# Twelve more gate tiles take high and low activations as one 512-column operand, and VectorE adds the halves

**Profile.** One profiled execution on the slowest core, in us unless ns is written; L12 is line 12 of the kernel. 1 busy time (PEld: TensorE's weight loads), 2 busy tenths in 40 slices (PEclk: granted clock), 3 DMA queues, 4 the chain that ended last, 5 costly groups with the idle time before them and its releaser, 6 DMA issues.

```text
span 1848.4 us, 30888 instructions
## 1 busy us (share of the span) xinstructions
PE 1786.0 (97%) x10814; PEld 1535.7 (83%) x10814; DVE 1272.5 (69%) x2158; ACT 891.5 (48%) x1507; POOL 1001.9 (54%) x431
## 2 busy tenths in 40 slices
PE   5999899998999999999999999999999999999999
PEld 1847579997978887788878799999999988888887
DVE  6586667888548777424433369988999957777776
ACT  3033754445445454433353546665555554555553
POOL 4034146443775543775437778877776654444443
PEclk8999999999999999999999999999999999999999
DMA  8787247886665555543325455544544455555554
GB/s 324 260 302 252 87 145 239 281 278 214 209 204 182 182 193 165 178 159 114 103 92 171 159 173 182 182 163 163 166 160 149 149 184 193 193 192 194 193 193 169
DMA packets 95322, 346.00 MB, mean 187 GB/s; under 512 B 10544, under 2 KB 12032, under 8 KB 94592
## 3 DMA queue, kind: packets, MB, share of 16 engines
q1 hardware_dynamic: 78048, 283.67, 46.1%
q10 hardware_dynamic: 17184, 61.11, 9.5%
HBM read 343.66 MB, written 1.08 MB: 187 GB/s over the span
## 4 chain that ended last, share of the span: by engine, by line
PE 74%; DVE 12%; issue 6%; DMA 3%; POOL 3%; ACT 2%; DVEq 0%; ACTq 0%; POOLq 0%; SPq 0%
PE ps L626 26%; PE ps L561 19%; PE ps L573 6%; PE ps L579 3%; POOL ring_lo L506 3%; PE ps L696 2%; PE ps L782 2%; PE ps L545 2%; PE ps L849 2%; DMA ring<-stream 2%; PE ps L796 2%; PE ps L1014 1%; DVE arena L2812 1%; DVE ps L2809 1%; DMA cst<-consts 1%
## 5 line engine op out<-in xcount | busy, mean ns | idle before, releaser
L506 POOL TENSOR_TENSOR ring_lo<-ring,ring_hi 128x1024 fp32r<-128x1024 f32 x371 | 901.6, 2436 | 659.2 <-ACT ring_hi L500 657.6
L500 ACT ACTIVATE ring_hi<-ring 128x1024 fp32r<-128x1024 f32 x502 | 531.9, 1060 | 515.5 <-DMA ring<-stream 513.7
L561 PE MATMUL ps<-h_span,ring_hi 128*128 128x256 f32 x3168 | 416.2, 284 | 0.0
L561 PEld LDWEIGHTS ps<-h_span,ring_hi 128*128 128x128 f32 x3168 | 396.8, 192 | 5.5 <-issue 3.3
L626 PE MATMUL ps<-ring_hi,e_pair 128*128 128x512 f32 x1024 | 253.7, 389 | 0.8 <-DVE e_pair L2840 0.8
L2840 DVE TENSOR_TENSOR e_pair<-arena,e_pair 128x256 fp32r<-128x256 f32 x128 | 174.6, 1364 | 98.9 <-ACT e_pair L1850 98.2
L626 PEld LDWEIGHTS ps<-ring_hi,e_pair 128*128 128x128 f32 x1024 | 192.1, 188 | 41.0 <-issue 1.2
L561 PE MATMUL ps<-h_span,ring_lo 128*128 128x256 f32 x1584 | 222.4, 283 | 0.3 <-POOL ring_lo L506 0.2
L561 PEld LDWEIGHTS ps<-h_span,ring_lo 128*128 128x128 f32 x1584 | 204.3, 192 | 0.9 <-POOL ring_lo L506 0.9
L506 DVE TENSOR_TENSOR ring_lo<-ring,ring_hi 128x1024 fp32r<-128x1024 f32 x141 | 175.2, 1244 | 40.1 <-ACT ring_hi L500 39.9
L626 PE MATMUL ps<-ring_hi,arena_r 128*128 128x512 f32 x672 | 174.5, 392 | 2.2 <-ACT ring_hi L500 2.2
(11 more groups left out here) (301 smaller groups left out, 2305.4 us busy)
## 6 DMA issues: line engine op xcount, KB each, us to landing
ring<-stream SPq DMA_DIRECT2D x540, 512.0 KB, 3.3
arena<-aside_w ACTq DMA_DIRECT2D x49, 512.0 KB, 4.6
late<-aside_w ACTq DMA_DIRECT2D x21, 512.0 KB, 4.6
resid<-aside_w ACTq DMA_DIRECT2D x10, 512.0 KB, 5.8
arena<-scale_w ACTq DMA_DIRECT2D x8, 512.0 KB, 15.9
arena<-ln_rows ACTq DMA_DIRECT2D x8, 512.0 KB, 5.1
arena<-gate_cols ACTq DMA_DIRECT2D x2, 1024.0 KB, 4.9
arena<-decay ACTq DMA_DIRECT2D x1, 1536.0 KB, 6.8
```

The source lines that it names most:

```text
L500: act.activation(ring_hi[:, s, :], ring[:, s, :], ACT.Copy).then_inc(hi_ready, 1)
L506: eng.tensor_tensor(ring_lo[:, s, :], ring[:, s, :], ring_hi[:, s, :], ALU.subtract).then_inc(lo_ready[s], 1)
L561: m = pe.matmul(ps[:, bank, 0:T], w[:, kc * P:(kc + 1) * P], x[:, kc, :], start=begin, stop=w is w_lo and kc == KC - 1)
```

**Starting point.**

| what | value |
|---|---|
| median of three runs | 1854.79 us (1854.58 to 1856.01) |
| profiled execution | 1850.3 us, span 1848.4 us, mean granted clock 0.991 |
| PE busy | 1786.0 us, 97% of the span |
| DVE, ACT, POOL busy | 69%, 48%, 54% |
| 838 to 856 us (gates 4 to 7) | PE busy 18.00 of 18.00 us, DVE 5.47, clock 1.00 |
| 915 to 966 us (attention maps, gates 16 to 23) | PE busy 50.14 of 51.00 us, DVE 19.63, ACT 26.48, clock 1.00 |

**Computes.**

```python
def second_block(x, ...):
    ...
    h = rmsnorm(x, mix_norm_g[l])
    proj = h @ w_in[l]
    rq, rk, rv, rg, mq, mk, mv, ga, gb = jnp.split(proj, offsets, axis=-1)
    ...
    y_a = (from_heads(ret) * jax.nn.silu(rg)) @ ret_w_branch[l]
    ...
    att = moba_attention(mq, mk, to_heads(mv, MOBA_HEADS), rel_bias)
    y_b = from_heads(att) @ moba_w_branch[l]
    merged = jax.nn.sigmoid(ga) * y_a + jax.nn.sigmoid(gb) * y_b
    x = x + merged @ w_out[l]
    ...
```

**Patch.** The paired form is taken for all tiles from 4 on. Tiles 8 to 15 already have it, so 4 to 7 and 16 to 23 are new. Their drain moves from ACT to DVE (`sum_of_halves`, a reduction over the two halves of a bank). For tiles 4 to 7 ACT then applies Silu in place in SBUF. For tiles 16 to 23 the addition is a new last piece, `between(m)`, of DVE's step m, behind `values_of`.

```diff
+PAIR_GATES = 4
@@ TensorE
             def gate_tile(n, bank=None):
-                if 8 <= n < 16:
-                    h_pair_tile(gate_at(n), h_parts_2, h_hi_2, 4 + n % 2)
+                b = 4 + n % 2 if bank is None else bank
+                if n >= PAIR_GATES:
+                    h_pair_tile(gate_at(n), h_parts_2, h_hi_2, b)
                 else:
-                    h_tile(gate_at(n), h_hi_2, 4 + n % 2 if bank is None else bank)
+                    h_tile(gate_at(n), h_hi_2, b)
+                mark["gate", n] = b, fills[b].n
@@ ScalarE, gate_drain
-                if 8 <= n < 16:
-                    drains[4 + n % 2].add()
+                b = 4 + n % 2 if bank is None else bank
+                if n < PAIR_GATES:
+                    drain(b, zz[:, 16 + n, :], func)
                 else:
-                    drain(4 + n % 2 if bank is None else bank, zz[:, 16 + n, :], func)
+                    drains[b].add()
+                if PAIR_GATES <= n < 8:
+                    act.wait_ge(emptied[b], drains[b].now())
+                    act.activation(zz[:, 16 + n, :], zz[:, 16 + n, :], func).then_inc(gate_silu, 1)
@@ VectorE
-            def attention(n_maps, max_of, norm_of, values_of):
+            def attention(n_maps, max_of, norm_of, values_of, between):
                 for m in range(n_maps + 1):
                     if m < n_maps:
                         max_of(m)
                     if m >= 1:
                         norm_of(m - 1)
                     if m >= 4 and m % 2 == 0:
                         values_of(m // 2 - 2)
+                    between(m)
                 values_of(n_maps // 2 - 1)
...
+            def summed_gate(n):
+                b, fill = mark["gate", n]
+                sum_of_halves(zz[:, 16 + n, :], b, fill)
...
                 dve.scalar_tensor_tensor(out=dst, in0=dst, scalar=mqg if f < 2 else param("mk_g"), in1=ps[:, b, :],
                                          op0=ALU.mult, op1=ALU.mult).then_inc(emptied[b], 1)
+                summed_gate(4 + f)
...
-            def summed_gate(n):
-                sum_of_halves(zz[:, 16 + n, :], 4 + n % 2, mark["gates"][n % 2] + 2 + (n - 8) // 2)
-
+            dve.wait_ge(gate_silu, 8 - PAIR_GATES)
             summed_gate(8)
...
-            attention(16, max_m, norm_and_low, values_m)
+            attention(16, max_m, norm_and_low, values_m,
+                      lambda m: summed_gate(15 + m // 2) if m % 2 == 0 and 2 <= m <= 16 else None)
```

More of the change, by code:

```diff
@@ L489, in build @@
         gate_exp = sem("gate_exp")
+        gate_silu = sem("gate_silu")
         mark = {}
```

**After the run.** Run time went up by 0.6%.

The changed kernel takes 1865.02 us in the median of 22 runs (1856.02 to 1868.55), the kernel before 1850.97 us beside it (22 runs, 1845.56 to 1858.01). The ratio is 1.006 with a 95% interval of 1.0048 to 1.0072, that is 9 to 13 us slower (the medians lie 14.1 us apart, the means 12.0). The profiled execution took 1866.4 us, its span is 1863.0 us, at a mean granted clock of 0.985 (before 0.991). Single runs of either kernel scatter by some 12 us: in eight profiles of kernels that are alike up to gate tile 4, the first map starts anywhere from 913 to 920 us.

A forecast was written before the change was run, and what follows sets the result against it. PE was taken to bound the attention maps (busy 50.1 of 51 us, clock 1.00) and gates 4 to 7. Three stalls of 1.7 us, 5.1 us, less 0.8 us saved, gave +4.3 us: 1859.1 us, range 1856.2 to 1860.9.

The forecast's parts named there:

- The waits: Attention maps, m = 6, 10, 14: PE stands until DVE's addition behind `values_m` frees bank 5; 1.7 us each, 5.1 us.
- The gain: Twelve newly paired gate tiles: 2.79 us each in the chain of waits instead of 2.86, saving 0.8 us.
- 5.1 - 0.8 = +4.3 us: Whole kernel: three stalls in the maps less the saving of twelve tiles; PE has no slack to absorb it.
- The route to the other side: After the maps: weight stream runs ahead in stalls, later waits shrink; only 0.8 us remain, 1854.0 us; no separate chance given.

The follow-up runs named there:

- waits of 1.4 us: Changed kernel, but tiles 4 to 7 and 16 to 23 plain, DVE copying 16 to 23 out behind `values_m`; ratio to before 1.0028.

**Why the prediction had the direction and missed the size.**

The prediction was slower by 4.3 us, 1859.1 us with a range up to 1860.9; measured are 1865.0 us, 9 to 13 us slower. (It started from 1854.8 us, a median of three runs, where the kernel before has 1851.0 in 22, so by the difference the miss is larger than by the time.)

The main cause: in the score maps of the second block VectorE adds the halves of the gate tile behind `values_m`, TensorE stands idle until then, and behind these waits it runs at 1.2 instead of 2.4 GHz for some microseconds. In the profiles this stage grew from 50.0 to 61.4 us, 5.0 of it more idle time and some 6.8 the lower clock. With the addition moved ahead of `values_m`, and nothing else, the kernel took 0.9996 of the time before (0.9977 to 1.0015) and the stage 49.6 us: the loss comes from that order.

- The waits were right. Forecast were three of 1.7 us, from the end of `values_m`, the 0.69 us of the addition and the hand-over; the trace shows three of 1.65 us. A fourth, behind the first of the eight gate tiles, was overlooked and costs little: 0.77 us against 0.46.
- The gain was right: a paired tile takes 2.80 us in the chain, a plain one 2.86, and tiles 4 to 7, paired alone, left the time unchanged (ratio 1.0, 0.9985 to 1.0016).
- The step that failed is the sum, "5.1 - 0.8 = +4.3 us". It priced the waits at their length, with everything behind them at the granted clock of 1.00 of the profile before. That was the clock of a stage almost without waits (0.9 us in 50.0). In the changed kernel the stage of the maps, 61.4 us, runs at 0.89 on average, which costs about 61.4 x 0.11 = 6.8 us in the profiled run, more than the waits themselves; and for the same products TensorE is busy 55.45 us there, but 48.7 us where the addition was moved ahead. 50.0 us before, plus 5.0 of waits, less 0.6 for eight tiles, plus 6.8, give 61.2; the trace has 61.4.
- That the clock could fall, and at what price, stood in the profile before, some 20 us ahead of the maps, though TensorE shows as busy there without a pause (15.00 of 15.00 us from 883 to 898, clock 0.77). In its chain of waits (start us, us, what) a paired tile behind 32 products of one column takes 3.62 + 1.50 us instead of 1.84 + 0.95:

```profile
888.59 4.40 PE ps L1118 x32
892.99 3.62 PE ps L573 x8
896.61 1.50 PE ps L579 x8
```

- That it is the idling which brings the clock down is supported by filling the waits: with two products that nobody reads put into each of the three waits, 1.72 us long, the delay remained, the clock of the maps was 1.00 in the profile, and the stage took 55.1 us; with three products the clock was 1.00 as well. The paired products by themselves are not to blame, since without the waits they run at 1.00. The Trainium skill, "TensorE: Matmul & The Clock Gate", section "HAM oscillation — how this bites in real kernels", describes the same pattern for waits on transfers between tiles: TensorE drops to half its clock, and the next tile starts cold. The trace agrees: behind each of the three waits there are stretches at 0.50 to 0.55. The waits of the page's example are longer than those measured here; 1.65 us were enough.
- The route to the other side, that the stalls are absorbed by the weight stream, did not come true: from the first product of `ret_out`, the projection behind the maps, to the end the changed kernel takes 882.1 us, before 882.8, and the other profiles have 882.0 to 884.1, so nothing that could be told from scatter is given back.

The mean granted clock of each run is on record beside its time, and shows that the lower clock was not peculiar to the profiled run. In 11 of the 22 runs of the changed kernel it was 0.984 to 0.986, below each of the 52 runs of the kernel before for which it was recorded (0.987 to 0.994). These 11 took 1864.6 to 1868.6 us; the other 11 took 1859.6 in the median. The averages, 0.9875 against 0.9906, make by estimate at most 0.0031 x 1861 = 5.8 us (not all of the time hangs on TensorE's clock); with 4.4 us of waits and tiles that is up to 10.2 us, of the 9 to 13 measured. By the same estimate the kernel with two products in each wait lost up to 1.9 us over its 12 runs (0.9898 against 0.9908), each such figure being uncertain by more than 1 us.

What stays open is how regularly the clock falls, and whether the paired form matters for it. The profile of the changed kernel has three falls behind three waits. With plain tiles and waits of the same length it has one, the runs being 1.0053 times as long as before (1.0035 to 1.0070) against 1.0048 to 1.0072, and the loss by the clock up to 2.9 us (0.9893 against 0.9908) against 5.8. Whether the paired form makes a fall likelier, or this is chance between runs, was not settled; nor was it tested why the clock falls behind the products of one column, where TensorE shows as busy.

**What to carry to other kernels.**

When a buffer's release moves to another engine, look up what stands ahead of it in that engine's order and on whom that waits: here an engine with only 25 of 61 us of work made the busy one wait, and moving one line cured it. Where a change makes TensorE wait in a stretch that ran without waits, the price is the wait plus what the clock may lose behind it; give the range room for that. A stretch at the lower clock anywhere in the profile before shows what such a loss costs; so read the clock beside the busy time.

**What the runs showed of the hardware that was not expected.**

Waits of 1.65 us, in a stretch where PE was busy for 49.2 of 50.0 us before, were enough to be followed by the lower clock, behind three of three in one profile and behind one of three in another with the same waits; with waits of 1.4 us it was one of three. None of the six places at which the waits were filled with products, in one profile each of two kernels, was followed by it. The fall also differs from run to run behind the same products: the first eight products of the paired tile behind the 32 products of one column, ahead of the maps, took 1.95 us in three of the eight profiles, and in the other five 2.46 to 3.62. A product of 512 columns on the float32 identity ran as two instructions that took 0.43 us each in the chain of waits, 0.86 us together, where the rounded (fp32r) products of 512 columns step by 1.85 / 8 = 0.23 us.
